# Attention in head pairs on array halves, values stationary, and projection units in thirds

## The chip, the cores and the metric

One core of one Trainium2 chip runs the whole layer. Its engines work side by side, each on its own queue in order: TensorE (PE) multiplies, VectorE (DVE), ScalarE (ACT) and GpSimd (POOL) do elementwise work, SyncE (SP) issues most transfers. They are tied by semaphores. The metric is the device time of one execution in microseconds.

## The reference, cut to what matters

```python
proj = x @ w_in[l]                       # 512 x 1024 times 1024 x 2564
fq, fk, fv, dq, dk, dv, cb, cc, ch, pu, fl = jnp.split(proj, offsets, axis=-1)
log_f = log_sigmoid(fl + b_f)            # 4 gate logits a token
ya = softmax(q k^T / 8 + c_t - c_s) v    # 4 forgetting heads, c = cumsum(log_f), causal
yb = dilated_attention(dq, dk, dv)       # 4 heads, windows (128,1), (512,4), (2048,16)
yc = cb * conv3(cc * ch)                 # 4 groups, causal, width 3
yd = pooled means of pu, a linear map, a scale
mix = concat([ya, yb, yc, yd]) @ w_o
x = layer_norm(ALPHA * x + mix)
x = layer_norm(ALPHA * x + moe_ffn(x, route(x)))   # 16 experts, two a token
```

The sequence has 512 tokens, the model 1024 channels, a head 64. There are 8 heads of attention: 4 forgetting, 4 dilated. The three dilated patterns are one softmax over all keys with the logarithm of the number of patterns that hold a key added to its score.

## The kernel before, in words

Tokens are four tiles of 128 (NT), channels eight chunks of 128 (NC). A product that must be as exact as fp32 is made of three fp32r products: every operand is rounded (its high part, `_H`, written by ACT) and the rest is kept (its low part, `_L`, written by DVE as the difference); high times high, high times low and low times high are summed in PSUM. Attention itself (scores, transposes, values) is plain fp32, of which the trace shows two records a matmul.

The program goes in this order: x is transposed and split; the gate logits are made, tokens stationary (lines 639 and 641); then the input projection, in 20 units. A unit is 128 output channels by 512 tokens, 24 matmuls of 512 columns (L668, L669 for the high weights, L672 for the low ones), or for the two value blocks half of the tokens by 256 channels, 48 matmuls of 256 columns (L661 to L663). Units alternate between two PSUM banks (`start_unit` waits until the unit two places before is emptied). Their weights come in blocks of 256 columns through four buffers; `split_high` on ACT and `split_low` on DVE make the parts of a piece of 128 columns, four pieces ahead of TensorE, in a ring whose place comes free when a unit has been multiplied.

Six units come first (UNITS0). Then follow the eight heads. For each one TensorE makes the scores of the four row tiles (L722, row i with (i+1)*128 keys), multiplies the values of the head before (L755, 128 probabilities stationary, 64 value columns moving), runs the two whole projection units of FILL[h], and transposes the probabilities (`turn_probs`, L738). DVE adds the bias and takes the peak (`row_peaks`, L1154, L1159), ACT takes the exponential and its sum (L1716), DVE and ACT copy the turned probabilities to SBUF, and DVE divides the head's output by the sums (`empty_head`, L1169). Every second head TensorE turns the pair's output (`turn_pair`, L768). For the forgetting heads POOL writes bias and mask ahead, from sums of the gates that a 4-row matmul spreads (L682). In the last part ACT and DVE round and split the eight pieces of mixer output (`split_mix`) and the output weights (`split_out`), partly into the place of the transposed x, which is free only when the last unit is done; TensorE begins the output projection (`out_high` L810, `out_low` L817) as they come.

The order is written out by hand on each engine: the lists UNITS0, FILL and MIX_ORDER set it, and each engine walks them with its own loop. SP issues the loads in its own order; those of x (second time) and of the first expert wait until the last unit is multiplied. Behind the output projection come the layer norm, the router and the experts, which the change leaves alone.

## Time and profile before

| | us |
|---|---|
| three runs, median (lowest to highest) | 627.83 (625.91 to 628.96) |
| the profiled execution | 620.68 |
| its span, first to last instruction | 618.4 |
| busy: PE, DVE, ACT, POOL | 560.4, 413.9, 338.4, 123.8 |
| mean granted clock of TensorE | 0.964 |

The profiled execution is one of its own and was 7.15 us shorter than the median of the timed runs. The busy times are sums over the span; matmuls are pipelined, so that neighbouring records overlap, and how fast TensorE goes is read from the distance of their starts, as the chain of waits gives it. In the chain each row is a piece of the way that ended last: its start, its length, and the engine and line that it went through; "issue" is time in which nothing that is recorded was waited for.

### The profile page before, as it was taken

The page shows a single profiled execution, that of the slowest core. Times are in us where ns is not written, and L with a number is a line of the kernel's source. Part 1 is how long each engine was busy: PE and PEld are TensorE (multiplying, and loading weights), DVE is VectorE, ACT ScalarE, POOL GpSimd, SP SyncE. Part 2 cuts the span into 40 slices and gives each one's busy share as a digit, 9 for nine tenths or more (in the row PEclk, how much of TensorE's full clock was granted, in tenths as well). Part 3 has the DMA queues.
Part 4 walks back from the last instruction along what each step waited for, and adds up shares of the span by engine and source line. Part 5 has one row for each costly group of instructions (what it writes and reads, how often), then busy time and mean ns, then how long its engine had stood idle before and what let it go on. Part 6 is the DMA issues. An engine that isn't in the chain of part 4 may idle for free.

```text
span 618.4 us, 7765 instructions
## 1 busy us (share of the span) xinstructions
PE 560.4 (91%) x2808; PEld 422.8 (68%) x2808; DVE 413.9 (67%) x635; ACT 338.4 (55%) x496; POOL 123.8 (20%) x93
## 2 busy tenths in 40 slices
PE   5999999999899889976899999999999999998930
PEld 3977777877587668865677767777776777665720
DVE  3321231444433566777568898888889888989687
ACT  3222322334221760647377779777777977867461
POOL 0001522408300010001302222201222221100575
PEclk9999998999999989997899999999999999999985
DMA  9613220271200942253999999999999999992623
GB/s 283 181 33 104 68 69 1 69 286 56 68 1 1 373 175 89 116 203 98 383 350 390 382 381 397 376 374 384 385 382 398 391 379 380 386 363 95 202 97 136
DMA packets 39413, 143.53 MB, mean 232 GB/s; under 512 B 8245, under 2 KB 18613, under 8 KB 35289
## 3 DMA queue, kind: packets, MB, share of 16 engines
q1 hardware_dynamic: 36296, 132.14, 57.5%
q0 software_dynamic: 2944, 10.49, 5.4%
q10 hardware_dynamic: 144, 0.52, 0.2%
q8 instruction: 18, 0.29, 0.2%
q14 instruction: 11, 0.08, 0.0%
HBM read 133.05 MB, written 10.09 MB: 231 GB/s over the span
## 4 chain that ended last, share of the span: by engine, by line
PE 81%; DVE 7%; issue 5%; ACT 2%; DMA 2%; POOL 1%; DVEq 0%; POOLq 0%; SPq 0%; ACTq 0%
PE bank L915 9%; PE bank L668 5%; PE bank L669 5%; PE bank L672 5%; PE bank L810 5%; PE bank L903 5%; PE bank L907 5%; PE bank L904 4%; PE bank L989 4%; PE bank L990 4%; PE bank L942 4%; PE bank L921 4%; PE bank L722 3%; PE bank L755 2%; PE bank L817 2%
## 5 line engine op out<-in xcount | busy, mean ns | idle before, releaser
L1985 POOL DMA_INDIRECT v_region<-x_rows,small x16 | 47.2, 2950 | 259.8 <-DVE small L1355 259.2
L1387 DVE TENSOR_TENSOR low_w<-wbuf,down_H 128x1024 fp32r<-128x1024 f32 x64 | 75.0, 1212 | 2.3 <-ACT down_H L1827 2.3
L1293 DVE TENSOR_TENSOR low_w<-wbuf,up_H 128x1024 fp32r<-128x1024 f32 x64 | 74.2, 1213 | 0.4 <-ACT up_H L1759 0.4
L1363 DVE TENSOR_TENSOR low_w<-wbuf,gate_H 128x1024 fp32r<-128x1024 f32 x64 | 74.1, 1220 | 0.0
L1759 ACT CAST gate_H<-wbuf 128x1024 fp32r<-128x1024 f32 x64 | 62.5, 1062 | 0.0
L1827 ACT CAST down_H<-wbuf 128x1024 fp32r<-128x1024 f32 x64 | 62.5, 1056 | 0.0
L1759 ACT CAST up_H<-wbuf 128x1024 fp32r<-128x1024 f32 x64 | 62.3, 1048 | 0.0
L668 PE MATMUL bank<-xT_H,in_H 128*128 128x512 f32 x128 | 54.0, 422 | 0.0
L669 PE MATMUL bank<-xT_L,in_H 128*128 128x512 f32 x128 | 53.0, 414 | 0.0
L989 PE MATMUL bank<-up_H,xH 128*96 128x512 f32 x128 | 51.4, 402 | 0.0
L990 PE MATMUL bank<-up_H,xL 128*96 128x512 f32 x128 | 51.1, 399 | 0.0
L903 PE MATMUL bank<-gate_H,xH 128*96 128x512 f32 x128 | 51.0, 399 | 0.0
L904 PE MATMUL bank<-gate_H,xL 128*96 128x512 f32 x128 | 50.1, 391 | 0.0
L915 PE MATMUL bank<-down_H,hH 128*96 128x512 f32 x128 | 40.6, 399 | 2.8 <-issue 2.8
L1097 DVE TENSOR_TENSOR low_w<-wbuf,in_H 128x1024 fp32r<-128x1024 f32 x20 | 25.4, 1307 | 22.3 <-ACT in_H L1640 22.3
L915 PE MATMUL bank<-down_H,hL 128*96 128x512 f32 x128 | 40.0, 394 | 0.0
L1856 ACT COPY mix_region<-bank 96x512 f32<-96x512 f32 x30 | 16.0, 583 | 43.1 <-PE bank L921 43.1
L1370 DVE TENSOR_TENSOR xL<-bank,xH 128x384 fp32r<-128x384 f32 x32 | 16.4, 553 | 28.6 <-ACT xH L1815 28.6
L1944 POOL TENSOR_SCALAR probs_region<-cbc_region,small 128x128 f32<-128x128 f32 (+3 forms) x16 | 17.8, 1113 | 88.2 <-ACT cbc_region L1681 62.8
L942 PE MATMUL bank<-low_w,xH 128*96 128x512 f32 x128 | 33.3, 402 | 0.0
L907 PE MATMUL bank<-low_w,xH 128*96 128x512 f32 x128 | 33.3, 402 | 0.0
L921 PE MATMUL bank<-low_w,hH 128*96 128x512 f32 x128 | 32.2, 393 | 0.0
(218 smaller groups left out, 1131.3 us busy)
## 6 DMA issues: line engine op xcount, KB each, us to landing
wbuf<-in_w_gate_dram SPq DMA_DIRECT2D x16, 2048.0 KB, 12.8
wbuf<-in_w_up_dram SPq DMA_DIRECT2D x16, 2048.0 KB, 17.1
wbuf<-in_w_down_dram SPq DMA_DIRECT2D x16, 2048.0 KB, 12.3
wbuf<-in_w_in_dram SPq DMA_DIRECT2D x10, 1024.0 KB, 5.4
y_rows<-mix_region SPq DMA_DIRECT2D x15, 384.0 KB, 11.8
x_sb<-in_x_dram SPq DMA_DIRECT2D x8, 512.0 KB, 6.3
wbuf<-in_w_o_dram SPq DMA_DIRECT2D x1, 4096.0 KB, 15.2
x_rows<-wbuf SPq DMA_DIRECT2D x4, 512.0 KB, 3.5
```

Of the source, the lines that this page charges most:

```text
L668: nc.tensor.matmul(tile, in_H(k)[:, c, :], xT_H[:, :, c, :], start=(c == 0), stop=False)
L669: nc.tensor.matmul(tile, in_H(k)[:, c, :], xT_L[:, :, c, :], start=False, stop=False)
L903: nc.tensor.matmul(o[0:CAP, :], xH[b][:, c, :], w[:, c, :], start=(c == 0), stop=False)
L904: nc.tensor.matmul(o[0:CAP, :], xL[b][:, c, :], w[:, c, :], start=False, stop=False)
L907: return nc.tensor.matmul(o[0:CAP, :], xH[b][:, c, :], w, start=False, stop=stop)
L915: nc.tensor.matmul(y_bank[half][0:CAP, :], part[:, c * CAP:(c + 1) * CAP], down_H[c][:, half * 512:(half + 1) * 512], start=(c == 0 and pa ...
L989: nc.tensor.matmul(u_bank[0:CAP, :], xH[b][:, c, :], up_H[:, c, :], start=False, stop=False)
L990: mm = nc.tensor.matmul(u_bank[0:CAP, :], xL[b][:, c, :], up_H[:, c, :], start=False, stop=(c == NC - 1))
L1293: nc.vector.tensor_tensor(up_L[b][:, c, :], up_w[b][:, c, :], up_H[:, c, :].bitcast(F32), ALU.subtract).then_inc(up_low, 1)
L1363: nc.vector.tensor_tensor(gate_L[b][:, c, :], gate_w[b][:, c, :], gate_H[:, c, :].bitcast(F32), ALU.subtract).then_inc(gate_low, 1)
L1387: nc.vector.tensor_tensor(down_L[b][:, c, :], down_w[b][:, c, :], down_H[c].bitcast(F32), ALU.subtract).then_inc(down_low, 1)
L1759: nc.scalar.copy(high[:, c, :], w[:, c, :]).then_inc(high_ready, 1)
```

## The change

- Gate logits turned: the 4 gate columns are stationary and x moves, 512 tokens wide. The result (4 rows) is copied and turned back by four small transposes for the bias and the logarithm.
- Heads in pairs. The scores of two heads stand side by side, one on the upper and one on the lower 64 rows of the array, row tile by row tile. The causal mask of the forgetting heads is added by a bf16 matmul (identity times mask); the column bias is added by DVE while it takes the peak. The row bias falls away, since it is the same for a whole row of the softmax. POOL has no attention work left.
- All scores carry the opposite sign, so that DVE's minimum is the negative peak that the exponential needs.
- The probabilities are divided by their sums before they are transposed (`normalise`). DVE copies the turned rows of one head, ACT those of the other.
- Values stationary: 64 value columns of a head are held, the turned probabilities move, up to 512 wide; the two heads write the two halves of the partitions. The result is already turned, so that `turn_pair` goes.
- Each unit is cut in thirds, and the thirds stand between the steps of a pair: twelve a pair. Four units come first, not six.
- The pool units run at the start of the last pair; ACT writes their rounded result and DVE their low part, straight from PSUM, and DVE's is what empties the unit.
- The first half of the output weights is rounded and split in the third and fourth pair, into places that are free by then. The output projection takes pieces 5 and 3 last, for the first two tiles together.
- SP: blocks pu and dv change places; the layer-norm vectors are loaded after the first half of the output projection, together with the slot numbers, and expert 1's down weights before it.

```diff
-BLOCKS = ["fq", "fk", "fv", "dq", "dk", "dv", "pu", "cc", "ch", "cb"]
+BLOCKS = ["fq", "fk", "fv", "dq", "dk", "pu", "dv", "cc", "ch", "cb"]
-UNITS0 = [("fq", 0), ("fq", 1), ("fk", 0), ("fk", 1), ("fv", 0), ("fv", 1)]
-FILL = [[("dq", 0), ("dq", 1)], [("dk", 0), ("dk", 1)], [("dv", 0), ("dv", 1)], [("pu", 0), ("pu", 1)],
-        [("cc", 0), ("ch", 0)], [("cb", 0), ("cc", 1)], [("ch", 1), ("cb", 1)], []]
-UNITS = UNITS0 + [u for f in FILL for u in f] + [("pool", 0), ("pool", 1)]
+UNITS0 = [("fq", 0), ("fq", 1), ("fk", 0), ("fk", 1)]
+NPAIR = NH // 2
+FILL = [[("fv", 0), ("fv", 1), ("dq", 0), ("dq", 1)], [("dk", 0), ("dk", 1), ("pu", 0), ("pu", 1)],
+        [("dv", 0), ("dv", 1), ("cc", 0), ("ch", 0)], [("cb", 0), ("cc", 1), ("ch", 1), ("cb", 1)]]
+POOL_UNITS = [("pool", 0), ("pool", 1)]
+UNITS = UNITS0 + [u for f in FILL[:-1] for u in f] + POOL_UNITS + FILL[-1]
 NX = 2 * NT
-ON_DVE = ("fv", "dv", "ch", "cb")
+ON_DVE = ("fv", "dv", "ch", "cb", "pool")
...
-MIX_ORDER = [0, 1, 2, 4, 5, 6, 7, 3]
+MIX_ORDER = [0, 1, 6, 7, 2, 4, 5, 3]
+LOW_ORDER = [0, 1, 2, 4, 5, 3]
+LATE = 2
...
             sp.dma_start(o_w, w_o_v).then_inc(wo_in, 16)
-            sp.wait_ge(pool_ready, 2)
-            sp.dma_start(ln_gb[:, 0, :], ln1_g.broadcast_to([P, D])).then_inc(ln1_in, 16)
-            sp.dma_start(ln_gb[:, 1, :], ln1_b.broadcast_to([P, D])).then_inc(ln1_in, 16)
             block_multiplied(len(BLOCKS) - 1)
             for t in range(NT):
...
             sp.dma_start(gate_w[0].rearrange("p c n -> p (c n)"), w_gate_v[0]).then_inc(gate_in[0], 16)
             sp.dma_start(up_w[0].rearrange("p c n -> p (c n)"), w_up_v[0]).then_inc(up_in[0], 16)
             sp.dma_start(down_w[0], w_down_v[0]).then_inc(down_in[0], 16)
-            sp.wait_ge(wo_full, 1)
+            sp.dma_start(down_w[1], w_down_v[1]).then_inc(down_in[1], 16)
+            sp.wait_ge(wo_full, NT)
+            sp.dma_start(ln_gb[:, 0, :], ln1_g.broadcast_to([P, D])).then_inc(ln1_in, 16)
+            sp.dma_start(ln_gb[:, 1, :], ln1_b.broadcast_to([P, D])).then_inc(ln1_in, 16)
...
-            for t in range(NT):
-                for c in range(NC):
-                    nc.tensor.matmul(misc_bank[:, 8 * t:8 * t + 8], xT_H[:, t, c, :], wf_parts[:, c, :],
-                                     start=(c == 0), stop=False)
-                    mm = nc.tensor.matmul(misc_bank[:, 8 * t:8 * t + 4], xT_L[:, t, c, :], wf_parts[:, c, 0:4],
-                                          start=False, stop=(c == NC - 1))
+            z_row = misc_bank[0:4, :].rearrange("p (t q) -> p t q", t=NT)
+            for c in range(NC):
+                nc.tensor.matmul(z_row, wf_parts[:, c, 0:4], xT_H[:, :, c, :], start=(c == 0), stop=False)
+                nc.tensor.matmul(z_row, wf_parts[:, c, 0:4], xT_L[:, :, c, :], start=False, stop=False)
+                mm = nc.tensor.matmul(z_row, wf_parts[:, c, 4:8], xT_H[:, :, c, :], start=False, stop=(c == NC - 1))
...
+            def project_third(u, part):
...
+                o = unit_bank[n % 2] if part else start_unit(n)
...
                 else:
                     tile = o[:, :].rearrange("p (t q) -> p t q", t=NT)
+                    if part == 0:
+                        pe.wait_ge(in_high, k + 1)
+                    if part < 2:
+                        for c in range(4 * part, 4 * part + 4):
+                            nc.tensor.matmul(tile, in_H(k)[:, c, :], xT_H[:, :, c, :], start=(c == 0), stop=False)
+                            nc.tensor.matmul(tile, in_H(k)[:, c, :], xT_L[:, :, c, :], start=False, stop=False)
+                    else:
+                        pe.wait_ge(in_low, k + 1)
+                        for c in range(NC):
+                            mm = nc.tensor.matmul(tile, piece_of(in_L[slot_of(k)], k)[:, c, :], xT_H[:, :, c, :],
+                                                  start=False, stop=(c == NC - 1))
...
+            def scores(p, i):
+                g, m = p // 2, p % 2
+                if i == 0:
+                    unit_emptied(pe, unit_no(("fd"[g] + "q", m)))
+                    unit_emptied(pe, unit_no(("fd"[g] + "k", m)))
+                    if p == 0:
+                        pe.wait_ge(masks_ready, 1)
+                n = (i + 1) * P
+                q, k = qkT[:, 4 * g + m, i * P:n], qkT[:, 4 * g + 2 + m, 0:n]
+                for b in range(2):
+                    s = 2 * (NT * p + i) + b
                     if s >= 2:
                         pe.wait_ge(peak_ready, s - 1)
+                    half = slice(b * HD, (b + 1) * HD)
+                    mm = nc.tensor.matmul(score_bank[b][:, 0:n], q[half], k[half], start=True, stop=(g == 1))
+                    if g == 1:
+                        mm.then_inc(score_full, 1)
+                if g == 0:
+                    for b in range(2):
+                        nc.tensor.matmul(score_bank[b][:, i * P:n], ident_b, tri_b, start=False,
+                                         stop=True).then_inc(score_full, 1)
+            def turn_probs(p, i):
+                row = NT * p + i
+                pe.wait_ge(norm_ready, row + 1)
+                for b in range(2):
+                    if row:
+                        pe.wait_ge(turn_act if b else turn_dve, row)
                     for j in range(i + 1):
+                        mm = nc.tensor.transpose(turn_bank[b][:, j * P:(j + 1) * P],
+                                                 probs[b][:, OFF[i] + j * P:OFF[i] + (j + 1) * P], ident)
                     mm.then_inc(turn_full, 1)
+            def weigh_values(p):
+                g, m = p // 2, p % 2
                 unit_emptied(pe, unit_no(("fd"[g] + "v", 1)))
+                pe.wait_ge(turn_dve, NT * p + NT)
+                pe.wait_ge(turn_act, NT * p + NT)
+                if p:
+                    mix_made(pe, p - 1)
                 else:
                     pe.wait_ge(router_ready, 1)
+                for j in range(NT):
+                    for b in range(2):
+                        hh = 2 * m + b
+                        mm = nc.tensor.matmul(head_bank[b * HD:(b + 1) * HD, j * P:S],
+                                              v_sb[:, g, j, hh * HD:(hh + 1) * HD],
+                                              probsT[b][:, NT * P * j:NT * P * j + (NT - j) * P],
+                                              start=(j == 0), stop=(j == NT - 1))
                 mm.then_inc(head_full, 1)
...
+            for p in range(NPAIR):
+                def project_thirds(first, last):
+                    for n in range(first, last):
+                        project_third(FILL[p][n // 3], n % 3)
+                scores(p, 0)
+                if p == NPAIR - 1:
+                    pool_units()
+                project_thirds(0, 1)
+                scores(p, 1)
+                project_thirds(1, 2)
+                if p:
+                    weigh_values(p - 1)
+                project_thirds(2, 3)
+                scores(p, 2)
+                project_thirds(3, 4)
+                scores(p, 3)
+                project_thirds(4, 6)
+                turn_probs(p, 0)
+                if p == 0:
+                    spread_sums(2)
+                project_thirds(6, 7)
+                turn_probs(p, 1)
+                project_thirds(7, 8)
+                turn_probs(p, 2)
+                if p == 0:
+                    spread_sums(3)
+                project_thirds(8, 10)
+                turn_probs(p, 3)
+                project_thirds(10, 12)
+            weigh_values(NPAIR - 1)
...
+            def row_peaks(p, i):
+                n = (i + 1) * P
+                if p and i == 0:
+                    dve.wait_ge(turn_full, 2 * NT * p)
+                for b in range(2):
+                    s = 2 * (NT * p + i) + b
+                    if p < 2 and i == 0:
+                        dve.wait_ge(cum_act, 2 + 2 * p + b)
                     dve.wait_ge(score_full, s + 1)
+                    nc.vector.tensor_tensor_reduce(out=probs[b][:, OFF[i]:OFF[i] + n], in0=score_bank[b][:, 0:n],
+                                                   in1=(cbc[b][:, 0:n] if p < 2 else dil[:, S - n:S]), scale=1.0,
+                                                   scalar=3.0e38, op0=ALU.add, op1=ALU.min,
+                                                   accum_out=npeak[:, s:s + 1]).then_inc(peak_ready, 1)
+            def normalise(p, i):
+                s = 2 * (NT * p + i)
+                n = (i + 1) * P
+                dve.wait_ge(exp_ready, s + 2)
+                done(nc.vector.reciprocal(rtotal[:, s:s + 2], total[:, s:s + 2]))
+                for b in range(2):
+                    row = probs[b][:, OFF[i]:OFF[i] + n]
+                    ins = nc.vector.tensor_scalar(row, row, rtotal[:, s + b:s + b + 1], None, ALU.mult)
+                ins.then_inc(norm_ready, 1)
...
+            def split_pool_mix(c):
+                dve.wait_ge(mix_high, MIX_ORDER.index(6 + c) + 1)
+                nc.vector.scalar_tensor_tensor(out=mix_L[:, 6 + c, :], in0=unit_bank[unit_no(POOL_UNITS[c]) % 2][:, :],
+                                               scalar=pool_s[:, c:c + 1], in1=mix_H[6 + c].bitcast(F32),
+                                               op0=ALU.mult, op1=ALU.subtract).then_inc(unit_dve, 1)
...
+            for p in range(NPAIR):
+                row_peaks(p, 0)
+                if p == NPAIR - 1:
+                    split_pool_mix(0)
+                    split_pool_mix(1)
+                row_peaks(p, 1)
+                normalise(p, 0)
+                if p:
+                    split_head_mix(p - 1)
+                after_unit(FILL[p][0])
+                row_peaks(p, 2)
+                normalise(p, 1)
+                row_peaks(p, 3)
+                after_unit(FILL[p][1])
+                if p == NPAIR - 1:
+                    split_conv_mix(4)
+                normalise(p, 2)
+                empty_turned(p, 0)
+                normalise(p, 3)
+                empty_turned(p, 1)
+                empty_turned(p, 2)
+                after_unit(FILL[p][2])
+                empty_turned(p, 3)
+                if p >= NPAIR - 2:
+                    split_out(0, 2 * p - 4)
+                    split_out(0, 2 * p - 3)
+                after_unit(FILL[p][3])
+            split_conv_mix(5)
+            split_head_mix(3)
...
+            for p in range(NPAIR):
+                exponentials(p, 0)
+                if p == NPAIR - 1:
+                    round_pool_mix(0)
+                    round_pool_mix(1)
```

What stands on the engines now, at three places. TensorE, the gate logits; before (`xT_H` and `xT_L` are the parts of the transposed x, `wf_parts` those of the gate weights):

```order
L639 MATMUL bank<-wf_parts,xT_H 128x8 [waits wf_high,wf_low,unit_dve]
L641 MATMUL bank<-wf_parts,xT_L 128x4
L639 MATMUL bank<-wf_parts,xT_H 128x8
L641 MATMUL bank<-wf_parts,xT_L 128x4
L639 MATMUL bank<-wf_parts,xT_H 128x8
```

and now:

```order
L666 MATMUL bank<-xT_H,wf_parts 4x512 [waits wf_high,wf_low,unit_dve]
L667 MATMUL bank<-xT_L,wf_parts 4x512
L668 MATMUL bank<-xT_H,wf_parts 4x512
L666 MATMUL bank<-xT_H,wf_parts 4x512
L667 MATMUL bank<-xT_L,wf_parts 4x512
```

64 matmuls with 8 and 4 columns of result have become 24 with 4 rows of 512.

TensorE, the pool units (`local_region`); before they stand behind the last head's transposes and ahead of its values and of the output projection:

```order
L738 MATMUL bank<-cst,probs_region 128x128 [waits turn_dve,exp_ready]
L738 MATMUL bank<-cst,probs_region 128x128 x3
L787 MATMUL bank<-local_region,small 128x512 [waits unit_dve,pool_ready,poolw_in]
L787 MATMUL bank<-local_region,small 128x512 [waits unit_dve,pool_ready]
L755 MATMUL bank<-v_region,probs_region 128x64 [waits turn_act,head_dve,turn_dve,unit_dve]
L755 MATMUL bank<-v_region,probs_region 128x64 x9
```

and now behind the first scores (`heads_region`) of the last pair, with the unit cb, 0 next:

```order
L754 MATMUL bank<-heads_region 128x128 [waits peak_ready,unit_act]
L754 MATMUL bank<-heads_region 128x128 [waits peak_ready]
L799 MATMUL bank<-local_region,small 128x512 [waits unit_act,pool_ready,poolw_in]
L799 MATMUL bank<-local_region,small 128x512 [waits unit_dve,pool_ready]
L697 MATMUL bank<-xT_H,in_H 128x512 [waits in_high,unit_dve]
L698 MATMUL bank<-xT_L,in_H 128x512
```

They moved forward by the length of a whole pair, and the unit behind them waits for `unit_dve`, which is counted up by DVE's low part of a pool unit.

DVE, between the last peaks of a head and the copies of its turned rows; before, fifth head (L1097 splits weights, L1192 to L1197 are the convolution, L1179 the copies):

```order
L1165 RECIPROCAL small<-small 128x4 [waits exp_ready]
L1169 TENSOR_TENSOR osb_region<-bank,small 128x4x64 [waits head_full,dve_step]
L1097 TENSOR_TENSOR low_w<-wbuf,in_H 128x8x128 [waits in_high] x2
L1192 TENSOR_TENSOR local_region<-bank,local_region 128x512 [waits chan_in,unit_act,pads_ready,unit_full]
L1195 TENSOR_SCALAR local_region<-local_region,small 128x512 [waits unit_dve]
L1197 SCALAR_TENSOR_TENSOR local_region<-local_region,small 128x512 [waits dve_step] x2
L1179 COPY probs_region<-bank 128x128 [waits head_full,turn_full,dve_step]
L1179 COPY probs_region<-bank 128x256 [waits head_full,turn_full]
L1179 COPY probs_region<-bank 128x384 [waits head_full,turn_full]
```

and now, in the third pair (L1171 empties a unit of values, L1136 splits weights, L1203 and L1206 normalise a row, L1214 copies a turned row):

```order
L1193 ISA attn,small<-bank,cst 128x512 [waits score_full]
L1193 ISA small 128x1
L1171 COPY v_region<-bank 128x512 [waits unit_full]
L1136 TENSOR_TENSOR low_w<-wbuf,in_H 128x8x128 [waits in_high] x2
L1203 RECIPROCAL small<-small 128x2 [waits exp_ready]
L1206 TENSOR_SCALAR attn<-attn,small 128x384 [waits dve_step]
L1206 TENSOR_SCALAR attn<-attn,small 128x384
L1214 COPY attn<-bank 128x128 [waits head_full,turn_full]
L1203 RECIPROCAL small<-small 128x2 [waits exp_ready]
L1206 TENSOR_SCALAR attn<-attn,small 128x512 [waits dve_step]
L1206 TENSOR_SCALAR attn<-attn,small 128x512
L1214 COPY attn<-bank 128x2x128 [waits turn_full]
```

The two splits now stand between the last peaks and the normalisation, and the copies of rows 0 and 1 behind those of the normalisation of rows 2 and 3.

## Rows read from the trace of the kernel before

**Rows 1.** By stretch: us; busy (count) PE, PEld, DVE, ACT, POOL; clock, DMA, GB/s

```profile
16.40:30.20 13.80, 13.79 (x65) 13.80 (x65) 4.63 (x4) 2.94 (x4) 0.00 (x0) 1.00 0.65 175
...
71.20:206.94 135.74, 129.64 (x665) 101.05 (x664) 55.24 (x155) 43.46 (x96) 38.11 (x42) 0.97 0.24 83
206.94:221.00 14.06, 10.54 (x63) 7.51 (x62) 8.44 (x14) 13.23 (x26) 2.95 (x2) 1.00 1.01 424
...
286.00:556.00 270.00, 265.23 (x1301) 187.87 (x1301) 235.65 (x274) 202.75 (x260) 45.37 (x15) 0.99 1.00 376
```

**Rows 2.** Chain of waits, 219 to 246 us: start, length, what

```profile
219.10 1.78 DVE mix_L L1221
...
221.02 6.56 PE bank L810 x20
...
242.08 3.67 PE bank L810 x16
```

**Rows 3.** Chain of waits, 14 to 76 us

```profile
17.40 0.21 PE bank L639
...
30.83 0.43 PE bank L669
...
34.62 0.23 PE bank L668
...
45.50 0.43 PE bank L668
```

**Rows 4.** By stretch, TensorE alone: us, busy (count), granted clock, DMA, GB/s

```profile
75.30:78.70 3.40, 3.40 (x10) 0.51 0.02 5
...
222.10:225.50 3.40, 3.40 (x9) 0.51 0.23 93
```

**Rows 5.** Chain of waits, attention; the last row is of the pool products

```profile
88.26 0.98 PE bank L738 x7
...
90.16 1.77 PE bank L722 x4
91.93 2.38 PE bank L755 x20
94.30 1.05 PE bank L682 x2
...
210.11 1.73 PE bank L787 x4
```

**Rows 6.** Timeline of DVE from 51 us: start, us, engine, line, operation

```profile
52.78 1.23 DVE L1097 TENSOR_TENSOR low_w<-wbuf,in_H 128x1024 fp32r<-128x1024 f32 x1 [6.70 <-ACT in_H L1640]
...
185.22 0.29 DVE L1154 CUSTOM_DVE_ANT_0 probs_region<-bank,cst 128x128 f32<-128x128 f32 x1 [0.43 <-PE bank L722]
...
195.29 0.69 DVE L1192 TENSOR_TENSOR local_region<-bank,local_region 128x512 f32<-128x512 f32 x1 [5.06 <-PE bank L672]
196.02 0.49 DVE L1195 TENSOR_SCALAR local_region<-local_region,small 128x512 f32<-128x512 f32 x1
196.54 1.54 DVE L1197 SCALAR_TENSOR_TENSOR local_region<-local_region,small 128x512 f32<-128x512 f32 x2
...
201.41 0.61 DVE L1179 COPY probs_region<-bank 128x128 f32<-128x128 f32 x2
```

**Rows 7.** Timeline of ACT, rounding, exponential, scaling

```profile
57.24 0.59 ACT L1657 COPY heads_region<-bank 128x512 f32<-128x512 f32 x1 [4.42 <-PE bank L672]
57.72 1.05 ACT L1640 CAST in_H<-wbuf 128x1024 fp32r<-128x1024 f32 x1
...
185.74 0.40 ACT L1716 ACTIVATE probs_region<-probs_region,small 128x128 f32<-128x128 f32 x1 [0.46 <-DVE small L1159]
...
211.01 0.69 ACT L1667 ACTIVATE mix_region<-bank,small 128x512 f32<-128x512 f32 x1 [0.28 <-PE bank L787]
```

**Rows 8.** DMA issues: engine, count, KB each, median us to landing

```profile
wbuf<-in_w_up_dram SPq DMA_DIRECT2D x16, 2048.0 KB, 17.1
...
ln_gb<-in_ln_g_dram SPq DMA_DIRECT2D x2, 512.0 KB, 6.4
```

486 lines of the change are left out of this document (185 added, 301 removed).

## The prediction

> **What bounds the kernel now.** I read first the view by stretch [rows 1]. From 286 to 556 us the experts run with TensorE busy 265.2 of 270.0 us; the change does not touch them, so they only shift. In front of them, up to 242.08 us, where the first half of the output projection ends, TensorE is also nearly always occupied: 13.79 of 13.80 us in the gate logits and 129.64 of 135.74 us in the attention stretch. So the end is set by TensorE's own queue: shorter work or shorter waits there come off one to one, and what DVE, ACT and POOL do counts only where TensorE waits for it.
>
> Then the chain of waits, to find where TensorE's time is not work [rows 2]. Between the last head and the output projection it waits for the roundings and splits of mixer outputs and output weights: in the 14.06 us from 206.94, 10.54 are busy, and the first 20 matmuls from 221.02 take 6.56 us where 20 at the 0.227 of the following 16 (3.67/16) take 4.5. Last the clock. A gate-logit matmul takes 213 ns, the first projection matmuls 0.43; the last slow one ends just behind 34.3 us, and from 34.62 they take 0.23 [rows 3]: 512 columns in 0.427 us is 1.2 GHz, the low level; the clock column prints 1.00 there because it has no event before 34.3. Later it shows 0.51 in three stretches of 3.4 us, at 75.3, 95.8 and 222.1 [rows 4]; each costs 1.7 us (the one at 95.8 reads like the first). Before the first two TensorE ran 64-row scores, 64-column value products and 4-row sums; before the third it waited.
>
> **What is not work before,** from 30.2 to 242.08: first matmuls at the low level 2.0, two low stretches 3.4, waits in the attention stretch 6.1, gap before the projection 3.5, its slow start 2.0. Together 17.0 of 211.9, so 194.9 is work.
>
> **Gate logits.** 64 matmuls of 8 or 4 columns at 0.213 (each is as long as the load of its 128 stationary columns) become 24 of 512 columns with 4 stationary ones. At the low level 24 x 0.427 = 10.2 against 13.8. If full-width streaming raises the clock here as it did 4.1 us into the projection (30.2 to 34.3) [rows 3], it is 4.1 low and 14 x 0.227 = 3.2 high, so 7.4, and the 2.0 of low projection matmuls go as well. Gain 8.4 with the early rise, 3.6 without. I take the early one: the matmuls stream the same operand at the same width; against it, only 4 of the array's columns take part, and the nearest 4-row work stood before a drop.
>
> **Attention work, per pair of heads.** A 512-column fp32 matmul of two records takes 0.865 (1.73 for two) [rows 5]. A head's scores are 1280 columns, 2.14; a pair 4.3 in both kernels. Each step to a narrower tile shape and back costs 0.2 in each direction: the 4-row sum takes 1.05 instead of 0.865 [rows 5] and the first full matmul behind one 0.43 instead of 0.23 [rows 3]. Before there are two score groups in a pair (0.8), after four (1.6), since thirds stand between. Two bf16 mask matmuls per row add 0.6 to the two forgetting pairs; their price lies between 0.1 (nothing but a 128-column stream) and 0.3 (a full fp32 transpose each, 0.14, [rows 5]) per row, I take 0.15. Values: 20 records bound by the load of 128 probabilities, 2.38 a head, 4.8 a pair, become 16 with the 64 value columns stationary, 2560 columns at 0.865 per 512, 4.3, and 0.4 of switching. The turn of the pair (4 transposes, 0.5) goes; the 20 transposes of probabilities stay. Sum per pair +0.2 (0.8 with masks), four pairs +2.1.
>
> **Do the halves overlap?** Scores of the two heads lie on different array rows, their value products on different columns. No row shows two matmuls at once, so the two ends are nothing, and nearly half of both. Each fp32 matmul is two records on one half; in order of issue only the second of one head can run beside the first of the other. That makes 3 record times of 4 in a score group (saves 1.1 a pair) and 9 of 16 in the values (1.9), 12 in four pairs; about 1 of it is eaten where TensorE then waits for VectorE. The nearest row, 1.77 for four records of one half, has no overlap; I still take 11, because different halves share neither operand rows nor result partitions, and give the other end its own chance. The Trainium skill (TensorE: Matmul & The Clock Gate, Part 3: Packing small matmuls) states that such tiles run concurrently, with 3.07 times the speed for four row tiles; by it the sum is the overlapped one. The Trainium skill (TensorEngine Tiling (Array Packing), Key Properties) says that changing the mode, not the tile, drains the engine; the 0.2 in [rows 3, 5] agree with a drain at a change of mode, and no row here alternates tiles.
>
> **Waits after.** A pair has 12 thirds of 1.82 (21.8 us) between its steps, so VectorE's and ScalarE's added work is covered: normalising adds 8 multiplications, at most 0.49 each [rows 6], some 3.4 a pair, against 8 negations and two 0.4 products removed; one copy per row moves to ScalarE. POOL's bias work was off the path and goes. What counts is order. VectorE takes the split of the next weights ahead of the attention step that TensorE wants next:
> - Second row's transposes. They need row 0 copied, which stands behind unit 1's emptying (0.6), ScalarE's rounding (1.05), the split (1.23), row 2's normalisation (0.9) and the copy (0.3): 4.3 with latencies, against 2.1 of TensorE work (0.28 and a third). Wait 2.1 in the second pair; 2.7 in the third (two splits), 1.5 in the first (two splits, a 1.25 sum between), 1.1 in the last. 7.4.
> - Scores of row 1 need row 0's peaks, behind the split for the last unit: about 3.3 against 2.4. 0.9 in the second and third pair, 0.2 in the first; 0.5 more at row 3. 2.5.
> - Last pair. The pool units use the two unit banks, and the next unit may start only when VectorE has made their low parts. That stands behind the convolution (0.69, 0.49, 1.54), a split (1.2), the first peaks (0.3), two exponentials (0.40 each and the reading of the sum, 1.1), ScalarE's 0.69 and VectorE's 0.7 [rows 6, 7]: 7.2 against 2.4 of scores and pool work. 4.8.
>
> Together 14.7, and 1.7 for one low stretch behind the last of them. Nothing is left of the gap at the output projection: its weights are rounded in pairs three and four, and 24 matmuls (5.4) run before pieces 5 and 3 are needed, which take 1.3 on ScalarE and VectorE.
>
> **Loads.** Those of x and of the first expert start when the last unit is multiplied, only 4 us before the projection instead of 20. x lands in time (first use 13 us later). The up weights, 17.1 from issue to landing [rows 8], come about when VectorE wants them; the second-half low parts are then ready some 1.5 us before TensorE asks. down of expert 1 goes ahead, and the layer-norm vectors (6.4, [rows 8]) go out only after the first half, some 6 before their first use: 0.5.
>
> **Sum.** Before, 16.4 to 242.08 is 13.8 + 17.0 + 194.9 = 225.7. After: 7.4 + 194.9 + 2.1 + 14.7 + 1.7 = 220.8; with overlap 209.8; plus 0.5 is 210.3, so 15.4 less. The profiled execution took 620.68 (span 618.4), and gives 605.3. The three runs have the median 627.83, 7.15 above it; on their scale 612.4.
>
> **Rivals.**
> - B: overlap, but the clock rises only with the projection, as before: 4.8 + 0.2 later, 617.4. For it: 4 of 128 columns. Chance 0.21.
> - C: no overlap, 11 more: 623.4 with the early clock (0.14), 628.2 without (0.10). For it: the single-half records stream at full cost. The second would be a change that moves much and gives nothing.
> - D, slower: every alternation between the halves costs the 0.2 to 0.25 that a change of shape costs in [rows 3, 5]. Four in the scores and seven in the values of a pair, 44 in all, 9 to 11 us, and no overlap: 633.4. It decides against the change once an alternation costs more than 0.1. Against: only the tile changes. Chance 0.13.
> - F: VectorE's order costs less than I have it, because splits arrive earlier than TensorE's units: 10 of the 14.7 go, 602. Chance 0.06.
> - My forecast A, overlap and early clock, 0.36.
>
> A measurement of this kernel tells 0.5%, 3.1 us, from no change. Faster by more: A, B, F and half of the first C, 0.70. Within: the other half and the second C, 0.17. Slower: D, 0.13. A alone, with its waits 4 us either way, spans 608 to 617; the range over the cases leaves out D and F and spans 606 to 629.
>
> **What would show it.** The gate logits: 24 records ending near 24 us, first spacing 0.43 and then 0.23 before the projection starts. Value products: 16 records in 2.6 us (overlap), 4.5 (none), 6 (drains). VectorE's low parts of the pool units as releaser of a wait near 5 us at the last pair's first unit; copies of turned rows as releaser of 1 to 3 us in each pair. No idle time between the last values and the output projection. First half ending near 227. The forecast is wrong if the matmul records of two halves follow each other, or if waits of another kind pass 5 us.

## The result and the profile after

The changed kernel took 602.41 us (median of four runs, 600.18 to 603.07), the kernel before 626.87 (618.15 to 628.96); the ratio is 0.969, with a 95% interval of 0.962 to 0.976. The prediction was 612.4, range 606 to 629: the direction is right, the size is not, and the time lies 3.6 us below the range. As a share of the 627.83 that it was scaled to, the forecast was 0.975 and the range 0.965 to 1.002; the ratio of 0.969 lies inside that.

Of 27 executions of the kernel before, 12 took 617.3 to 621.9 us, the profiled one (620.68) among them, and 15 took 625.1 to 630.2, among them the three shown ahead of the prediction; the ratio is of fast runs alone, and so nearer to 1 than the 0.961 of the two medians. The changed kernel's profiled execution (603.07) is the longest of its four, which lie within 2.9 us. Profiled against profiled the gain is 17.6 us, not the 24.5 of the medians.

Where TensorE's time goes by stretch, as [rows 1] showed it for before (us; busy time and count of TensorE, its weight loads, VectorE, ScalarE, POOL; clock, DMA share, GB/s):

```profile
16.85:24.00 7.15, 7.15 (x25) 2.50 (x25) 4.63 (x4) 2.95 (x4) 0.00 (x0) 1.00 1.01 302
51.50:197.85 146.35, 133.37 (x714) 98.42 (x713) 68.96 (x172) 51.89 (x119) 18.89 (x18) 0.97 0.20 68
197.85:219.70 21.85, 21.85 (x98) 18.12 (x97) 7.10 (x12) 8.65 (x13) 0.00 (x0) 1.00 1.01 404
286.00:540.00 254.00, 252.77 (x1233) 178.51 (x1232) 224.28 (x263) 194.28 (x248) 41.87 (x13) 1.00 1.00 377
```

The gate logits take 7.15 us instead of 13.80. Attention, with the projection units between its steps, still has 13.0 us without TensorE work. The first half of the output projection follows without a gap: 21.85 busy of 21.85, and it ends at 219.7 instead of 242.08. The experts are as full as before and only shifted.

The gate logits in the chain of waits (start, length, what):

```profile
19.91 0.40 PE bank L667
20.31 0.23 PE bank L668
```

The products before this take 0.43 us each, those behind it 0.23: from the 1.2 GHz level to the 2.4 GHz level, 3.5 us into the gate logits. In [rows 3] that step came only in the first projection unit, at 34.3.

Scores of a pair in the forgetting group (L754 scores, L759 masks) and in the dilated group, and the value products (L787), in the same view:

```profile
51.52 0.42 PE bank L754 x4
51.94 0.22 PE bank L759 x2
...
54.00 0.63 PE bank L754 x4
...
58.84 0.85 PE bank L754 x4
...
61.74 1.06 PE bank L754 x4
62.80 0.22 PE bank L759 x2
...
169.10 2.31 PE bank L787 x16
...
176.33 1.06 PE bank L754 x4
177.39 0.43 PE bank L697
```

Row 3 of both heads is four records of 512 columns in 1.06 us; one head alone would be 0.865 (half of the 1.73 for two products of 512 columns in [rows 5], the last row). So both heads cost one head's time and 0.2 us. The same holds at every row length: 128 columns alone would be 0.22, here 0.42 for both heads. The 16 value records are 2560 columns and take 2.31 us; one behind the other they would take 4.3 (an estimate, at 0.865 for 512). The single records show it directly: in scores and values the two heads' first records start 0.007 us apart, then the two second ones 0.007 apart. Both records of one head run beside both of the other.

TensorE's waits from 22 to 225 us (engine, line, whom it waited for, us in total, times, longest):

```profile
PE bank L770 <- DVE attn L1214: 7.0, 4, 2.7
PE bank L697 <- DVE mix_L L1232: 4.3, 1, 4.3
PE bank L754 <- DVE small L1193: 1.6, 3, 0.7
PE bank L849 <- DVE low_w L1241: 0.6, 1, 0.6
```

These are, in order: the transposes of the second row of each pair behind the copy of the first; the first unit of pair 3 behind the low part of a pooling product; scores behind the smallest elements of the row ahead; and the second half's first low-weight products. TensorE's clock in the stretches where it was low (us, busy, granted clock, DMA share, GB/s):

```profile
108.90:112.30 3.40, 3.40 (x13) 0.50 0.00 0
160.10:166.90 6.80, 4.76 (x12) 0.50 0.00 1
252.20:272.70 20.50, 12.54 (x75) 0.50 0.39 132
```

The first follows the wait of 2.0 us in pair 1, the second begins within the wait of 4.3; behind the wait of 2.7 in pair 2 the clock stays high. The third is the router. TensorE's last router logits, in the chain of before and then of after:

```profile
272.80 2.87 PE bank L838 x24
```

```profile
251.55 4.71 PE bank L870 x24
```

Before, these 24 products ran at the high level and the clock fell behind them, for 10.2 us. Now it falls at 252.2, within them, and stays low for 20.5 us.

So the gain of 22.2 us at the end of the first half (the next product starts at 219.74 instead of 241.92) is 17.6 at the first expert's first gate product (291.98 against 274.42) and 17.4 in the span. The 4.6 us between: 0.9 in the second half, most of it the wait at L849; 1.8 in the logits above; 1.9 from the token counts to the first expert, at the low level.

### The profile page after: what moved, and what is told of

Same layout as the page of the kernel before. It is cut to its first block, busy times and chain, and to the rows that moved or that the text cites. A ratio compares the mean times of both kernels' runs of the same rounds, so it can differ in the third digit from the quotient of the medians.

```text
span 601.0 us, 7383 instructions
## 1 busy us (share of the span) xinstructions
PE 538.6 (90%) x2672; PEld 393.1 (65%) x2672; DVE 413.0 (69%) x630; ACT 336.9 (56%) x499; POOL 95.2 (16%) x59
## 4 chain that ended last, share of the span: by engine, by line
PE 74%; DVE 9%; issue 6%; DMA 5%; ACT 3%; POOL 1%; SPq 0%; DVEq 0%; POOLq 0%; ACTq 0%
PE bank L954 9%; PE bank L702 5%; PE bank L942 5%; PE bank L946 5%; PE bank L943 5%; PE bank L1028 4%; PE bank L697 4%; PE bank L1029 4%; PE bank L981 4%; PE bank L960 4%; PE bank L698 4%; DMA wbuf<-in_w_up_dram 3%; PE bank L754 2%; PE bank L841 2%; PE bank L926 2%
## 5 line engine op out<-in xcount | busy, mean ns | idle before, releaser
L1834 ACT CAST up_H<-wbuf 128x1024 fp32r<-128x1024 f32 x64 | 62.3, 1049 | 11.4 <-DMA wbuf<-in_w_up_dram 11.4
L697 PE MATMUL bank<-xT_H,in_H 128*128 128x512 f32 x128 | 53.8, 421 | 4.3 <-DVE mix_L L1232 4.3
L1136 DVE TENSOR_TENSOR low_w<-wbuf,in_H 128x1024 fp32r<-128x1024 f32 x20 | 24.0, 1226 | 37.3 <-ACT in_H L1701 37.3
L1755 ACT ACTIVATE attn<-attn,small 128x128 f32<-128x128 f32 (+3 forms) x32 | 17.8, 556 | 33.7 <-DVE small L1193 33.7
L697 PEld LDWEIGHTS bank<-xT_H,in_H 128*128 128x128 f32 x128 | 24.9, 194 | 13.6 <-DVE mix_L L1232 5.1
```

What stands on the lines that cost most here:

```text
L697: nc.tensor.matmul(tile, in_H(k)[:, c, :], xT_H[:, :, c, :], start=(c == 0), stop=False)
L1834: nc.scalar.copy(high[:, c, :], w[:, c, :]).then_inc(high_ready, 1)
```

## Experiments

Where each kernel's time stands, read from TensorE's timeline (us from the span's start):

| kernel | first unit | output projection | first expert's gate product | span | low clock around the router |
|---|---|---|---|---|---|
| before | 30.06 | 213.82 | 291.98 | 618.4 | 10.2 |
| changed | 23.84 | 197.85 | 274.42 | 601.0 | 20.5 |
| gate_alone | 23.49 | 205.72 | 283.90 | 611.3 | 10.2 |
| gate_old | 30.29 | 205.59 | 278.62 | 605.8 | 10.2 |
| values_apart | 23.57 | 203.81 | 279.45 | 607.7 | 20.5 |
| masks_between | 24.00 | 204.69 | 278.55 | 604.7 | 10.2 |
| weights_late | 23.90 | 200.64 | 278.69 | 605.9 | 20.5 |
| whole_units | 23.68 | 192.46 | 268.05 | 595.0 | 20.5 |
| splits_late | 24.24 | 189.43 | 262.04 | 588.9 | 10.2 |
| pool_early | 23.39 | 198.35 | 273.93 | 600.5 | 20.5 |
| up_first | 23.45 | 197.93 | 271.92 | 601.2 | 17.1 |
| combo2 | 24.59 | 184.41 | 258.38 | 584.6 | 17.1 |
| combo3 | 24.52 | 183.99 | 255.91 | 580.8 | 10.2 |
| before_again | 30.17 | 219.40 | 297.98 | 624.2 | 17.1 |

From the output projection to the gate product the kernels of the changed form with 10.2 us of low clock need 71.9 to 73.9 us, those with 20.5 need 75.6 to 76.6 (weights_late, with a late projection, 78.1), and up_first and combo2, with 17.1, need 74.0. An edit in the attention stretch is therefore judged first by how long the output projection begins behind the first unit (174.0 us in the changed kernel), and then by the time.

**The value products of one head, then of the other (values_apart).** Do products on different column halves run side by side, and does the order of issue matter?

```
-                for j in range(NT):
-                    for b in range(2):
+                for b in range(2):
+                    for j in range(NT):
```

> The changed kernel, with the value products of a pair in another order: all of one head's four, then all of the other's, so that neighbouring products share one half of the array. Nothing else moves. If two products on different halves run fully beside each other, as the 2.31 us for a pair's 16 records says, a pair's products now take the 4.27 us of the 2560 + 2560 columns one behind the other: 2.0 us more in each of four pairs, 8 us in all, a time near 610. If halves overlap only in part (the prediction's 9 of 16), 1.7 us in a pair and 7 in all; if alternating costs something that staying on one half saves, less. If the time of these products is covered by a wait that ends at the same moment anyway, under 3 us in all. The granted clock should stay as it was.

Measured: 609.07 us (608.18 to 611.26), 6.7 more than the changed kernel. The timeline has the same 16 records:

```profile
90.13 3.93 PE L787 MATMUL bank<-attn,v_region 128*64 128x512 f32 x16
```

against, in the changed kernel,

```profile
90.43 2.37 PE L787 MATMUL bank<-attn,v_region 128*64 128x512 f32 x16
```

1.56 us in each of four pairs are 6.2, and the time from the first unit to the output projection grew by 6.2. So the order of issue alone takes these products from 3.9 to 2.3: neighbours on different halves run side by side. With one head behind the other 4.3 had been expected and 3.9 came. The single records show where the 0.4 went, alike in all four pairs: the second head's first record starts 1.56 us into the group, 0.006 behind the first head's first 256-column record and 0.43 ahead of that head's last product, which stands ahead of it in the program. So there is some overlap without alternation too, at the seam between the heads.

**A mask behind each head's scores (masks_between).** The same for row halves, pairs 0 and 1.

```
                     if g == 1:
                         mm.then_inc(score_full, 1)
-                if g == 0:
-                    for b in range(2):
+                    else:
                         nc.tensor.matmul(score_bank[b][:, i * P:n], ident_b, tri_b, ...)
```

> The changed kernel, with each head's bf16 mask product (whole array) right behind that head's score product, in pairs 0 and 1, instead of both behind both. The two heads' scores then can't run beside each other, and there are two more changes between half and whole array in each of 8 rows. Full overlap: a pair loses the second head's 0.22 + 0.43 + 0.65 + 0.87 = 2.2 us, and 4 x 2 x 0.2 = 1.6 us for the changes: 3.8 us a pair, 7.5 in two pairs, against which the first head's smallest element can start earlier where TensorE waits for it; a time near 609. The prediction's half overlap: 1.1 + 1.6 = 2.7 us a pair, 5.4 in all. If a change of shape costs nothing, 4.4 in all.

Measured: 605.66 us (602.97 to 606.79), 3.3 more; up to the output projection 6.7 more, of which the router's shorter low stretch gave back some 3. A row now reads

```profile
102.75 1.12 PE L754 MATMUL bank<-heads_region 64*128 64x512 f32 x2
103.81 0.23 PE L758 MATMUL bank<-ln_gb 128*128 128x128 bf16 x1
103.96 1.12 PE L754 MATMUL bank<-heads_region 64*128 64x512 f32 x2
```

1.06 for each head from start to start, where the changed kernel has 1.06 for both. Over the four rows that is 2.16 of columns and 4 x 0.2 of changes, 3.0 a pair; the two pairs are 5.9. Of the rest, 3.4 us more of low clock in this stretch can cost 1.7, and TensorE's waits at scores are 1.0 shorter (0.7 instead of 1.6). It agrees with full overlap; the 3.8 a pair that I had expected counted 0.2 for a change in both directions, where it is 0.2 for the step to the half and back together.

**Gate logits: the new form in the kernel before (gate_alone), the old form in the changed one (gate_old).** gate_alone has the loop below, the turning back over a ScalarE copy and four transposes; gate_old has it undone.

```
-            for t in range(NT):
-                for c in range(NC):
-                    nc.tensor.matmul(misc_bank[:, 8 * t:8 * t + 8], xT_H[:, t, c, :], wf_parts[:, c, :], ...)
+            for c in range(NC):
+                nc.tensor.matmul(z_row, wf_parts[:, c, 0:4], xT_H[:, :, c, :], ...)
...
```

> The kernel before, with the gate logits' part of the change alone: three products of 4 stationary columns by 512 for each chunk, then the turning back over a copy by ScalarE. If the clock rises 4 us into them, as in the changed kernel, they take 7.2 us instead of 13.8 and, with the two late low stretches aside, the time falls by 6.5 to 8.4 us, to 618 to 620 against 627. If the early clock in the changed kernel came from something else in it, the products take 10.2 us and the gain is 3.6. If what follows the gate logits waits for the first split weights anyway, under 2 us.

> The changed kernel, with the gate logits computed as in the kernel before (64 products of 8 or 4 columns, 128 stationary columns loaded for each). The part tried alone in the kernel before gave 6.6 us up to the first projection unit and removed its runs above 622 us. If it is worth the same here, the units start 6.4 to 6.8 us later, the profiled time is 609 to 611, and among the timed runs some lie another 7 to 11 us higher, as in the kernel before, with a lower mean clock. If the gap between the runs came from the attention part of the kernel before, all runs lie within 3 us of each other, near 610.

Measured: gate_alone 613.61 us (611.43 to 614.94; ratio to before 0.988, 0.977 to 0.998), gate_old 610.48 (607.67 to 612.76). In the traces the first unit starts 6.6 us earlier in gate_alone than before, and another 1.5 are gained by the output projection, the low-level products of the first unit: 8.1. In gate_old the unit starts 6.45 later and 1.3 more are lost: 7.7. The form of the gate logits is worth the same in both kernels, and by itself raises the clock early. The spread of 13 us of the kernel before comes back with neither: gate_alone's four times lie within 3.5 us, gate_old's within 5.1, and none of them is 7 higher than the rest, as I had thought it might be.

**The first half's output weights rounded late (weights_late).**

```
-                if p >= NPAIR - 2:
-                    split_out(0, 2 * p - 4)
-                    split_out(0, 2 * p - 3)
...
             split_head_mix(3)
+            for k in range(NT):
+                split_out(0, k)
```

(and the same on ScalarE behind its last head's output)

> The changed kernel, with the first half's output weights rounded and split behind the last head's mixer output instead of in pairs 2 and 3. ScalarE then has its eight copies of about 0.6 us between the last value products and the first output product: TensorE waits 5 to 6 us there, and a low stretch may follow (1.7): time 5.5 to 7.5 longer, near 609, less up to 1 that the shorter queues of ScalarE and VectorE give back in pairs 2 and 3. If the gap before the projection is set by VectorE's split of the last head's output and not by the weights, under 1 us longer.

Measured: 608.66 us (607.96 to 611.69), 6.2 more. TensorE's waits have one new row, and the old ones are unchanged:

```profile
PE bank L841 <- ACT o_H L1785: 4.8, 1, 4.8
```

So the early rounding is what removes the gap ahead of the projection. A low stretch of 6.8 us begins within this wait; in the pairs the clock is low for 3.4 us instead of 10.2, so that the projection begins only 2.7 later, counted from the first unit, and the rest is lost behind it.

**Whole units between the steps (whole_units).** The changed kernel's order is: scores 0, third, scores 1, third, values, third, scores 2, and so on. The order here, with the pool units, the sums of pair 0 and the condition on the values left out:

```
                scores(p, 0)
                project_thirds(0, 3)
                scores(p, 1)
                weigh_values(p - 1)
                scores(p, 2)
                project_thirds(3, 6)
                scores(p, 3)
                turn_probs(p, 0)
                project_thirds(6, 9)
                turn_probs(p, 1)
                turn_probs(p, 2)
                project_thirds(9, 12)
                turn_probs(p, 3)
```

> The changed kernel, with the projection units whole between the steps of attention: unit 1 behind row 0, value products behind row 1, unit 2 behind row 2, unit 3 behind the first turned row, unit 4 behind the third. Rows 1 and 2 in pair 0 and turned rows 1 and 2 in all pairs then follow with nothing between. If the thirds are what hides VectorE's smallest elements and copies, TensorE waits 1 to 2 us more at two or three places of each pair: 4 to 10 us in all, a time of 606 to 612. If only the total work between the pair's steps counts, since VectorE and ScalarE queue anyway, under 1.5 us either way.

Measured: 596.95 us (596.15 to 597.12), 5.4 *less*. Neither expectation had that. TensorE's waits from 22 to 225 us:

```profile
PE bank L697 <- DVE mix_L L1227: 4.7, 1, 4.7
PE bank L770 <- DVE attn L1209: 3.9, 6, 1.0
PE bank L799 <- DVE local_region L1250: 2.0, 1, 2.0
PE bank L787 <- DVE attn L1209: 0.8, 1, 0.8
PE bank L754 <- DVE small L1188: 0.5, 1, 0.5
```

The waits for turned rows fall from 7.0 to 3.9 and those for smallest elements from 1.6 to 0.5. The low stretch at 108.9 is gone. VectorE's queue holds its work in a fixed order, unit by unit between attention steps. With whole units the first and second unit of a pair end earlier against the rows, so the emptying and the splits that stand in VectorE's queue ahead of the rows are done sooner. That was a reading; the next experiment tests it.

It is not the whole of the gain. Up to the output projection 5.2 us are gained, but the waits together fall only from 13.0 to 11.8, since two rows are new (2.0 at L799, 0.8 at L787), and 3.4 us less of low clock are worth 1.7 at most. The other 2.3 are neither. TensorE goes from projection products to scores 8 times instead of 15 and to transposes 10 times instead of 18; that this is the rest was not tested.

**Weight splits behind the third turned row (splits_late).**

```
                 row_peaks(p, 3)
-                after_unit(FILL[p][1])
+                empty_only(FILL[p][1])
...
                 empty_turned(p, 2)
+                for k in pieces_after(FILL[p][1]):
+                    split_low(k)
                 after_unit(FILL[p][2])
```

(and the same move on ScalarE, for the rounding)

> The changed kernel, with the rounding and splitting of input weights that stood behind the second unit of a pair moved behind the third turned row, on both ScalarE and VectorE; the second unit's bank is still emptied where it was. If TensorE's waits for turned rows (7.0 us in four places) come from VectorE's two splits of 1.2 us ahead of the third row's scaling, 3 to 5 us of them go, and the time is 597 to 600. If something else on VectorE is just as late (row smallest elements, the scaling itself), or the next units now wait for their split weights, under 1 us shorter or longer.

Measured: 593.36 us (591.0 to 595.44), 9.0 less than the changed kernel. VectorE in pair 0, first in the changed kernel:

```profile
67.06 0.69 DVE L1171 COPY v_region<-bank 128x512 f32<-128x512 f32 x1 [2.75 <-PE bank L690]
68.19 2.36 DVE L1136 TENSOR_TENSOR low_w<-wbuf,in_H 128x1024 fp32r<-128x1024 f32 x2 [0.44 <-ACT in_H L1701]
...
70.66 0.75 DVE L1206 TENSOR_SCALAR attn<-attn,small 128x384 f32<-128x384 f32 x2
71.33 0.28 DVE L1214 COPY attn<-bank 128x128 f32<-128x128 f32 x1
```

then here:

```profile
68.25 0.75 DVE L1206 TENSOR_SCALAR attn<-attn,small 128x384 f32<-128x384 f32 x2
68.92 0.28 DVE L1214 COPY attn<-bank 128x128 f32<-128x128 f32 x1
```

The copy that TensorE waits for ends at 69.2 instead of 71.6, because two splits of 1.2 us and the wait for ScalarE's rounding no longer stand ahead of it. The waits at turned rows go from 7.0 to 1.0 (only pair 3's is left, behind the split of a mixer output, which was not moved), a low stretch goes and another shortens: 8.8 us up to the output projection, of which 6.0 are the waits and the rest, as far as it can be placed, the clock (3.4 us low instead of 10.2). I had expected 3 to 5. The other waits stand as they were, 4.3 and 1.6. In the trace the gain is 12.1 us, since the router's low stretch is 10.2 here and 20.5 in the changed kernel; the 9.0 are those of the medians.

**The pooling products in the middle of pair 2 (pool_early).**

```
-UNITS = UNITS0 + [u for f in FILL[:-1] for u in f] + POOL_UNITS + FILL[-1]
+UNITS = (UNITS0 + FILL[0] + FILL[1] + FILL[2][:2] + POOL_UNITS + FILL[2][2:] + FILL[3])
...
                 project_thirds(4, 6)
+                if p == NPAIR - 2:
+                    pool_units()
                 turn_probs(p, 0)
```

(with ScalarE's rounding ahead of the first turned row and VectorE's split ahead of the second)

> The changed kernel, with the two pooling products (and their rounding and split) moved from the start of pair 3 to the middle of pair 2, behind the second of its units and ahead of its first turned row. If TensorE's wait of 4.3 us at the start of pair 3 is for a bank that VectorE can only empty behind the convolution of pair 2, it goes, and one low stretch of 3.4 us behind it may go too (1.7); VectorE's two splits (1.5 us) now stand in the turned rows of pair 2, which can give back up to 1.5. Time 3 to 6 us shorter, 597 to 600. If VectorE is the bound at that place whatever the order, because its convolution has to be done before the next unit's bank anyway, the wait only moves: under 1 us.

Measured: 600.66 us (598.71 to 602.58), 1.8 less with overlapping ranges, and the output projection begins 0.9 later than the changed kernel's, counted from the first unit. The wait has only moved, as the second theory said:

```profile
145.27 0.80 PE L697 MATMUL bank<-xT_H,in_H 128*128 128x512 f32 x1 [4.10 <-DVE mix_L L1232]
```

The unit behind the pooling products still needs a bank that VectorE empties late in its queue. The wait of 2.7 for pair 2's turned row is gone behind it, 1.9 come at the scores of row 1 in pair 3, and the clock is low for 3.4 us more.

**The up weights loaded first (up_first).**

```
+            sp.dma_start(up_w[0].rearrange("p c n -> p (c n)"), w_up_v[0]).then_inc(up_in[0], 16)
             sp.dma_start(gate_w[0].rearrange("p c n -> p (c n)"), w_gate_v[0]).then_inc(gate_in[0], 16)
-            sp.dma_start(up_w[0].rearrange("p c n -> p (c n)"), w_up_v[0]).then_inc(up_in[0], 16)
```

> The changed kernel, with the load of the first expert's up weights issued ahead of that of its gate weights, nothing else. If ScalarE's and VectorE's work on the up weights between the output projection's halves is late because that load lands behind gate's 2 MB, the 0.6 us that TensorE waits for the second-half low weights (and about 1.0 us in the chain there) go, 0.6 to 1.0 us in all. If VectorE is late by its own load (x added, weights split) or the gate weights are now late for the first expert, nothing is gained.

Measured: 602.66 us (602.01 and 603.31), no gain. The wait of 0.6 at L849 is gone from TensorE's waits, ScalarE waits 5.9 us for the up weights instead of 11.4, and the first gate product starts 2.5 us earlier (272 against 274.4), some of it by the router's low clock of 17.1 instead of 20.5. Behind it the span needs 329.3 us where the other kernels need 325 to 328; a low stretch of 6.8 us in the first expert instead of 3.4 is part of that, the rest stays open; the load order by itself is not the reason, as combo2 below has it too and needs 326.2.

**Together (combo2, combo3).** splits_late, the up weights first, and two more: the pooling products go to the bank of the running sums, one in pair 2, one behind row 1 of pair 3, so that no unit waits for them; and the split behind a pair's fourth unit moves behind the next pair's first row. combo3 has whole units besides.

```
+                nc.tensor.matmul(misc_bank[:, :], pool_wd[:, c, :], pool_u[c][:, 16:528], ...).then_inc(pool_full, 1)
...
             for p in range(NPAIR):
                 row_peaks(p, 0)
+                if p:
+                    for k in pieces_after(FILL[p - 1][3]):
+                        split_low(k)
                 row_peaks(p, 1)
```

> The changed kernel with four edits: input weights of a pair's second unit rounded and split behind the third turned row (tried alone: 593.4); the two pooling products in the bank that the running sums leave free behind pair 0, the first in the middle of pair 2, the second behind row 1 of pair 3, so that no projection unit waits for their bank; the split of input weights behind a pair's fourth unit set behind the next pair's first row of smallest elements; and the up weights loaded first. If the 4.3 us at the start of pair 3 is a wait for that bank, it goes, with its 1.7 us of low clock, and another 1 us by the earlier row: 586 to 590. If VectorE, with the convolution of pair 2 in front of it, is the bound there anyway, the first row's smallest elements come 2 to 3 us late and TensorE waits at row 1 of pair 3 instead: 591 to 593.

> The same four edits with whole units between the steps instead of thirds. Whole units alone gave 5.4 us, the splits' place alone 9.0. If both gain by the same thing (VectorE free to scale and copy the rows that TensorE waits for), the sum is far from both: within 1.5 us of the kernel with thirds and the four edits. If the units' lengths gain by something of their own (VectorE not held at row 2 by a unit that ends late), another 2 to 4 us: 583 to 587. If the thirds pay once the splits are out of the way, whole units are 2 to 5 us slower, with waits at rows 1 and 2 of pair 0 and between turned rows 1 and 2.

Measured: combo2 587.69 us (586.16 to 590.45; ratio to before 0.948, 0.940 to 0.956), combo3 585.28 (582.81 to 586.21; 0.944, 0.937 to 0.950). combo3 beats both kernels: 17.1 us less than the changed one. TensorE's waits from 22 to 225 us, combo2 and then combo3:

```profile
PE bank L755 <- DVE small L1198: 2.6, 2, 2.2
PE bank L771 <- DVE attn L1219: 1.0, 1, 1.0
```

```profile
PE bank L755 <- DVE small L1193: 1.9, 2, 1.4
PE bank L771 <- DVE attn L1214: 1.6, 4, 0.4
PE bank L788 <- DVE attn L1214: 0.8, 1, 0.8
```

The 4.3 us at the pooling products are gone, 2.2 came back at row 1 of pair 3, in part the second theory of combo2. No low stretch is left between the first unit and the router. The two reach the output projection 159.8 and 159.5 us behind their first unit. So once VectorE's splits are out of the way, whole units give 0.3 us there and not the 5.2 that they gave alone: most of what they gained is the same thing. The near tie is itself a sum of two, as combo3 waits 4.3 us in this stretch and combo2 3.6, and the rest is 1.0 shorter. Of the 3.8 us between the two traces (2.4 between the medians) 3.4 come behind the start of the projection, where combo3's clock is low for 10.2 us around the router and combo2's for 17.1, with another 3.4 in the first expert.

**A second trace of the kernel before (before_again).** No edit.

> The kernel before, unchanged, for a second trace of it. Its times lie in two groups, 617 to 622 us with a mean clock of 0.961 to 0.967 and 625 to 630 with 0.946 to 0.953, and its one trace is of the lower group (620.7). If this execution falls in the upper group, its trace shows where: if the cause is the clock in the gate logits and first units, the first projection units run at 0.43 us a product for longer than the 4.1 us of the first trace; if it is the stretch of the router, the low clock there lasts 20 us and more instead of 10.2, at a cost of about 3.5; if it is a wait, it stands in TensorE's waits. If it falls in the lower group, the stages agree with those of the first trace within 0.5 us and the cause stays open.

Measured: 626.12 us, 5.4 more than the first trace's 620.68. Its waits are those of the first trace to the tenth. The difference stands in the clock, in the stretch from 166 us (us, busy, granted clock, DMA share, GB/s), and in the products of that stretch:

```profile
166.00:180.00 14.00, 14.00 (x44) 0.51 0.00 1
```

```profile
166.54 4.58 PE bank L722 x8
171.11 4.46 PE bank L755 x20
...
176.10 0.43 PE bank L669
```

Behind a wait of 3 us for VectorE's convolution TensorE runs at the 1.2 GHz level for 13.7 us, and two heads' scores and values take twice their time (4.46 for the 20 records that are 2.38 in [rows 5]). In the first trace the same wait stands at the same place and the clock stays high. The output projection begins 5.6 us later, the span is 5.8 longer. None of my three places was right: it is neither the gate logits nor a wait nor mainly the router. The router's stretch is low for 17.1 us instead of 10.2 here, but the 3.4 us at 222.1 of the first trace are missing, and from the projection to the gate product the two differ by 0.4.

## Why the prediction was right or wrong

**The scale, wrong: 7.8 of the 10.0 us.** The sum gave 605.3 for the profiled execution, and 603.07 came. I then added 7.15 us, the distance of before's trace from the median of its runs, as if it belonged to any kernel. It did not: the changed kernel's median lies 0.7 below its trace. In before_again 5.4 us of such a distance are there, and one low-clock stretch in the attention accounts for them. That all of before's longer executions have the same stretch is not shown, nor why gate_alone, with the same attention order, had none so far above its trace in four.

**Inside the sum: some 7.0 us too little gained in front of 219.7, 4.6 lost behind it that I did not have, on balance 2.2.** That the sum came within 2.2 is in good part luck, since the two have opposite signs and nothing ties them.

- Gate logits: 7.4 predicted, 7.15 measured, early clock and all. gate_alone and gate_old give 8.1 and 7.7 for the part, against 8.4. Rival B, with the clock rising only in the projection, fell.
- "Do the halves overlap?" was right in kind and mis-sized: the term "3 record times of 4" and "9 of 16" should have been "2 of 4" and "8 of 16". The premise that failed is that "only the second of one head can run beside the first of the other": first runs beside first and second beside second, 0.007 us apart. Against one head behind the other, scores and values of a pair save 4.1 us instead of 3.0 (2.1 and 2.0, with the 4.3 for the values an estimate). "0.2 in each direction" was 0.2 at the group and about 0.1 at the first product behind it. Together the scores cost 3.8 a pair in the forgetting group and 3.0 in the dilated one, and 0.1 to 0.3 a row behind them, where I had 5.4 and 4.8; the values 2.31 where I had 2.8. That is 6 to 7 us over four pairs. No rival had more overlap than the forecast. Rivals C and D fell, by values_apart above all: with alternation the products are faster, not slower. The Trainium skill (TensorE: Matmul & The Clock Gate, Part 3: Packing small matmuls) states that tiles of a small matmul run concurrently; the trace agrees, with about half the time for two tiles in rows (1.06 against 2 x 0.865 and a change) and in columns (2.31 against 4.3). The Trainium skill (TensorEngine Tiling (Array Packing), Key Properties) says that a change of mode drains and a change of tile does not; the trace agrees, 0.2 at each step to a half of the array, nothing between the halves.
- Masks: 0.15 a row predicted, 0.22 measured.
- Waits: 14.7 predicted, 13.0 measured, each in its place: turned rows 7.4 and 7.0, pooling products 4.8 and 4.3, row-1 scores 2.5 and 1.6. Rival F, that 10 of the 14.7 would go, fell. That the turned rows' waits come from VectorE's order is shown by splits_late, where 6.0 of the 7.0 go with the splits; for the pooling products pool_early and the combined kernels agree with it.
- Low clock: one stretch behind the last wait, 1.7, was predicted. There were 10.2 us of it, 3.4 behind the wait in pair 1 and 6.8 behind the pooling products, TensorE busy in 8.2 of them: 4.1 lost. Rows in these stretches run at half speed (L697 at 0.43 instead of 0.23).
- "Nothing is left of the gap at the output projection": right; weights_late puts 4.8 us back.
- Loads: "the second-half low parts are then ready some 1.5 us before TensorE asks" failed. They came 0.6 late. up_first, where the wait is gone, shows that the place of the up load is the reason.
- Behind the first half I had the stages only shifted. The router's low stretch grew from 10.2 to 20.5 us and cost most of the 4.6 (1.8 in the logits, 1.9 behind them, with the same waits in both). Nothing in the trace of before spoke for or against that; the other kernels show 10.2, 17.1 and 20.5 for the same code.

With the start 0.45 later than I had it, the terms measured add up to 5 to 6 of the 7.0 in front; the rest cannot be placed from these traces.

## What to carry to other kernels

Two matmuls on different halves of the array, equally long, cost here what one costs, when they are neighbours in TensorE's queue: issue them alternately, and count 0.2 to 0.3 us for each group that switches from the whole array to halves. When TensorE waits for VectorE in a kernel where VectorE is only 69% busy, look at what stands ahead of the awaited instruction in VectorE's queue and move the work that nobody wants yet behind it; here that alone gave 9 us by the medians, where the whole change gave 24.5. Do not carry the distance between one trace and a median over to another kernel: take a second trace before the sum is scaled.

## What the runs showed of the hardware that was not expected

- Around or behind a wait of 2 to 5 us on TensorE there was a low-clock stretch of 3.4, 6.8 or 13.7 us, or none: the same 3 us wait in the kernel before was followed by none in one execution and by 13.7 us in the other, where the output projection began 5.6 us later.
- A matmul on the other half of the array started 0.43 us ahead of one that stands before it in the program (values_apart, alike in four pairs).
- The level rose within the gate logits although only 4 stationary columns were in use, 3.5 us after they began.
- The clock around the router, in code that no edit touched, was low for 10.2, 17.1 or 20.5 us by the kernel, worth about 3 us between the ends (72 to 74 us with 10.2, 75.6 to 76.6 with 20.5, from the projection to the gate product). Small gains in front of it can be hidden or doubled by it.
